# Small experts as sides of two-block units in a top-4-of-32 expert layer

### Which function is being tuned?

```
logits = h @ router_w + router_b            # h: 1024 rows of 1024
top_logit, top_idx = top_k(logits, 4); gates = softmax(top_logit)
for each expert e of 32, for its rows:
    hu  = rows @ w1[e] + b1[e]               # 1024 -> 2048
    glu = min(hu[:, :1024], 7); lin = clip(hu[:, 1024:], -7, 7)
    act = glu * sigmoid(1.702 * glu) * (lin + 1)
    y[row] += gate * (act @ w2[e] + b2[e])   # 1024 -> 1024
```

### What does the change do?

An expert with 1 to 32 rows (expert 0 excepted) gets no unit of its own where a two-block unit is to be had: it is multiplied as the side of one, behind the unit's own last product. The two-block units are taken in order of the experts, at most all but one of them, and as many as there are such small experts; the rest of each expert's rows are cut into units of one block (128 rows). So a two-block unit in the loop always has a side. The last unit keeps its body for two blocks. A side's weights are loaded as a step of their own: the loops of units and of loads have different counts, and tables give each unit its first load step and the number of sides before it. The tables are rebuilt: 9 rows of 63 units, made by chains of small operations on VectorE and small products on TensorE in `route`; `add_last` of the last two tiles moves behind them on VectorE.

In a side, POOL loads its list of 32 places, gathers 32 rows, and later scatters 32 rows. TensorE turns the rows (8 small products), multiplies them by the raw fp32 pieces on four column groups, each group a quarter of the contraction, folds the four partial sums by a product with stacked identities, and likewise for the down products. High and low parts of the side's weights are not made. The parts of pieces 12 to 14 move from the unit's end into the side.

```diff
-UNITS = NE + TOPK * SEQ // CAP
+SMALL = 32
+BLOCKS = SEQ // P
+UNITS = (TOPK * SEQ + NE * (P - 1)) // P
...
+            for at, row in ((U_EXPERT, None), (U_SIZE, 4), (U_LIST, 6), (U_STEP, 8), (U_SIDES, 7)):
+                for i in range(BLOCKS):
+                    unit_row(at, i, ids if row is None else eight[:, row, i:i + 1], mine[:, i, :])
...
             last_rows(LT - 1)
-            pe.wait_ge(S["unit_step"], 2)
-            pe.matmul(pl[0:1, 0:4 * UNITS], ones[0:NE, 0:1], units[:].rearrange("e a u -> e (a u)"), start=True, stop=True).then_inc(S["counted"], 1)
+            pe.wait_ge(S["unit_step"], 4)
...
+            c.link(v.scalar_tensor_tensor(pairs_all, doubles_all, -1.0, smalls_all, ALU.add, ALU.min))
...
+            c.link(v.scalar_tensor_tensor(merged, merged, 0.0, doubles, ALU.max, ALU.min))
+            c.link(v.scalar_tensor_tensor(left, merged, float(-CAP), rows, ALU.mult, ALU.add))
...
-            with sp.Fori(0, before_last) as u:
-                en = expert_of(sp, u + 1)
+            with sp.Fori(0, loads) as u:
+                en = loaded_of(sp, u + 1)
...
                 with g.If(cnt > P):
-                    scatter(2)
+                    sides = sides_of(g, u)
...
+                    g.indirect_dma_start(side_rows, None, dram["v_rows"], bass.IndirectOffsetOnAxis(ap=side_idx[0:SMALL, 0:1], axis=0),
+                                         bounds_check=SEQ - 1, oob_is_err=False).then_inc(S["side_gath"], 16)
+                    rows_ready()
+                    for b in range(NB):
+                        scatter(b, S["main_out"], 16)
...
                 down(10)
-                down(11)
+                if nb == 1:
+                    down(11)
+                else:
+                    side = Side(u, step, base)
+                    side.turn()
+                    down(11)
+                    side.products()
...
+                def up(self, g):
+                    out = acc[g // 2][:, g % 2, :]
+                    if g == 2:
+                        pe.wait_ge(S["y_taken"], self.u * 2 + 1)
+                    for n in range(2):
+                        i = 2 * g + n
+                        self.loaded(i)
+                        for k in range(KH):
+                            mm = pe.matmul(out[k * SMALL:(k + 1) * SMALL, :], side_x[:, n * KH + k, :], raw[i][:, k * 512:(k + 1) * 512], start=(n == 0), stop=(n == 1))
+                        mm.then_inc(S["piece_done"], 1)
+
+                def fold(self, g):
+                    pe.wait_ge(S["side_copied"], self.sides * COPIED + SUM_COPIED[g])
+                    for c in range(4):
+                        at = (g // 2 * 4 + c) * SMALL
+                        mm = pe.matmul(tb[g % 2][:, at:at + SMALL], side_part[g % 2][:, c * P:(c + 1) * P], stack[:], start=True, stop=True)
+                    mm.then_inc(S["side_multiplied"], 1)
+
+                def products(self):
+                    pe.wait_ge(S["side_copied"], self.sides * COPIED + ROWS_COPIED)
+                    self.up(0)
+                    self.up(1)
+                    self.fold(0)
+                    self.up(2)
+                    self.fold(1)
+                    self.up(3)
+                    self.fold(2)
+                    self.fold(3)
+                    pe.wait_ge(S["side_stepped"], self.sides * STEPPED + GATED)
...
+                    for i in range(8, PIECES):
+                        self.loaded(i)
+                        for k in range(2):
+                            for j in range(2):
+                                q = (2 * k + j) * SMALL
+                                mm = pe.matmul(out[q:q + SMALL, :], side_a[:, 2 * (i - 8) + k, :], raw[i][:, k * D + j * 512:k * D + (j + 1) * 512], start=(i == 8), stop=(i == PIECES - 1))
+                        mm.then_inc(S["piece_done"], 1)
+                    pe.wait_ge(S["side_copied"], self.sides * COPIED + SUM_COPIED[4])
+                    for j in range(2):
+                        pe.matmul(acc[2][0:SMALL, 1 - j, :], sel[:, j, :], side_part[0], start=True, stop=True).then_inc(S["side_multiplied"], 1)
...
+                for n in range(4):
+                    side_sum(n, acc[n // 2][:, n % 2, :])
+                high(12, step, nb)
+                act.wait_ge(S["side_stepped"], sides * STEPPED + GLU_BOUND)
+                act.activation(side_glu, side_glu, ACT.Gelu_apprx_sigmoid).then_inc(S["side_copied"], 1)
+                high(13, step, nb)
+                side_sum(4, acc[2][:, 0, :])
+                high(14, step, nb)
...
+                if nb == 2:
+                    v.wait_ge(S["scattered"], u * (16 * NB))
                 gated(0)
...
+                rest(12, u)
+                rest(13, u)
+                for j in range(2):
+                    at = slice(j * 512, (j + 1) * 512)
+                    v.wait_ge(S["side_multiplied"], sides * MULTIPLIED + WEIGHED[j])
+                    v.scalar_tensor_tensor(side_rows[:, at], acc[2][0:SMALL, 1 - j, :], side_list[0:SMALL, 1:2], g2[0:SMALL, at], ALU.mult, ALU.mult).then_inc(S["side_stepped"], 1)
+                v.sem_inc(S["sides"], 1)
+                rest(14, u)
```

More of the change, by code:

```diff
@@ L2366, in _ @@
             v.tensor_tensor(lists[:], listed, offsets, ALU.add).then_inc(S["list_made"], 1)
-            low_gates(LT - 1)
[L2368 to L2382, removed]
@@ L2383, in _ @@
-            for j in range(1, PARTS):
-                c.did(v.scalar_tensor_tensor(units[:, 1, :], mine[:, j, :], more[:, 1, j:j + 1], units[:, 1, :], ALU.mult, ALU.add))
-                c.link(v.scalar_tensor_tensor(units[:, 3, :], mine[:, j, :], begin_all[:, j:j + 1], units[:, 3, :], ALU.mult, ALU.add))
+            v.wait_ge(S["counted"], 2)
+            c.link(v.tensor_copy(num[:, 3:7], pl[0:NE, 0:4]))
+            c.link(v.scalar_tensor_tensor(pairs_all, doubles_all, -1.0, smalls_all, ALU.add, ALU.min))
@@ L2621, in _ @@
                 cnt = count_of(g, u)
-                g.wait_ge(S["scattered"], u * (16 * NB))
-                g.wait_ge(S["y_taken"], u * 2 + 2)
-                g.wait_ge(S["now_ready"], u + 1)
-                alone(g, S["g_passed"])
-                def scatter(nb):
-                    for b in range(nb):
-                        n = 1 if b < nb - 1 else 1 + NB - nb
-                        g.indirect_dma_start(dram["sum"], bass.IndirectOffsetOnAxis(ap=idx_now[:, b:b + 1], axis=0), yo[:, b, :], None,
-                                             compute_op=ALU.add).then_inc(S["scattered"], 16 * n)
@@ L2634, in _, with rows_ready, scatter @@
-                with g.If(cnt > P):
-                    scatter(2)
+                def rows_ready():
+                    g.wait_ge(S["scattered"], u * (16 * NB))
+                    g.wait_ge(S["y_taken"], u * 2 + 2)
+                    g.wait_ge(S["now_ready"], u + 1)
+                    alone(g, S["g_passed"])
+                def scatter(b, done, n):
+                    g.indirect_dma_start(dram["sum"], bass.IndirectOffsetOnAxis(ap=idx_now[:, b:b + 1], axis=0), yo[:, b, :], None,
+                                         compute_op=ALU.add).then_inc(done, n)
@@ L2675, in _, with unit @@
                 turn(xg[0], r, r % 2).then_inc(S["turned"], 1)
-            def unit(u, nb, last=False):
+            def unit(u, step, nb, last=False):
                 base = u * GROUPS + FIRST
@@ L2785, in unit @@
                 up(3)
+                pe.wait_ge(S["sides"], step + 1)
                 up(4)
@@ L2884, in unit @@
                 act_part(0)
-                high(9, u)
+                high(9, step, nb)
                 swished(1)
```

284 lines of the change are left out of this document (225 added, 59 removed).

### Where does the old version spend its time?

The page is one execution under the profiler, slowest core; times in us unless marked ns, Lnnn a source line. Parts: engine busy times, 40 slices in busy tenths (PEclk is TensorE's granted clock), DMA queues, the critical chain, the costliest instruction groups (busy, mean ns, idle before and its releaser), DMA issues.

```text
span 2636.5 us, 45872 instructions
## 1 busy us (share of the span) xinstructions
PE 2537.0 (96%) x16403; PEld 2199.9 (83%) x16404; DVE 1941.6 (74%) x2379; ACT 1445.9 (55%) x1622; POOL 558.6 (21%) x468
## 2 busy tenths in 40 slices
PE   6999988999897999999999999999999999999998
PEld 4897777878786888888988989899989898898887
DVE  4337788566777886999879687866676678967696
ACT  5446656314433765777557465644464456746564
POOL 0035574303124111122212021101111111201111
PEclk9999999999997999999999999999999999999999
DMA  7121111262345997999879797866696688969793
GB/s 283 37 90 56 34 43 59 103 234 100 94 111 200 386 344 228 380 378 377 294 259 380 250 310 276 289 214 215 191 310 209 217 295 286 379 211 309 233 357 147
DMA packets 273544, 604.38 MB, mean 229 GB/s; under 512 B 21756, under 2 KB 53028, under 8 KB 272336
## 3 DMA queue, kind: packets, MB, share of 16 engines
q1 hardware_dynamic: 253136, 559.66, 59.2%
q0 software_dynamic: 20320, 43.51, 7.3%
HBM read 580.12 MB, written 46.97 MB: 238 GB/s over the span
## 4 chain that ended last, share of the span: by engine, by line
PE 61%; DMA 2%; issue 2%; DVE 1%; ACT 1%; POOL 0%; ACTq 0%; DVEq 0%; POOLq 0%; another core or an unknown queue 0%
PE e_acc L2693 12%; PE e_acc L2695 12%; PE e_acc L2694 12%; PE e_acc L2720 8%; PE e_acc L2723 8%; PE e_acc L2721 7%; DMA list_now<-lists 2%; PE e_tb L2670 2%; PE e_acc L2702 1%; DVE e_slot_r L2927 1%; ACT L2871 0%; POOL sum L2631 0%; DVE yo L3032 0%; ACT e_xhi L2834 0%; ACTq L2531 0%
## 5 line engine op out<-in xcount | busy, mean ns | idle before, releaser
L2830 ACT ACTIVATE whi<-e_slot 128x2048 fp32r<-128x2048 f32 x296 | 567.4, 1918 | 450.8 <-PE e_acc L2723 319.7
L2927 DVE TENSOR_TENSOR e_slot_r<-e_slot,whi 128x2048 fp32r<-128x2048 f32 x296 | 672.4, 2286 | 132.2 <-ACT whi L2830 132.2
L2720 PE MATMUL e_acc<-e_xhi,whi 128*128 128x256 f32 x1664 | 398.8, 282 | 4.3 <-ACT e_xhi L2834 4.3
L2830 ACT ACTIVATE whi<-slot 128x2048 fp32r<-128x2048 f32 x145 | 277.7, 1915 | 191.5 <-PE e_acc L2695 191.5
L2927 DVE TENSOR_TENSOR slot_r<-slot,whi 128x2048 fp32r<-128x2048 f32 x148 | 337.1, 2279 | 19.3 <-ACT whi L2830 19.3
L2693 PE MATMUL e_acc<-whi,e_ahi 128*128 128x512 f32 x800 | 320.6, 401 | 0.0
L2720 PEld LDWEIGHTS e_acc<-e_xhi,whi 128*128 128x128 f32 x1664 | 313.2, 188 | 7.4 <-ACT e_xhi L2834 7.4
L2631 POOL DMA_INDIRECT sum<-yo,e_idx_now x48 | 110.8, 2308 | 961.0 <-issue 481.3
L2695 PE MATMUL e_acc<-whi,e_alo 128*128 128x512 f32 x800 | 313.1, 391 | 0.0
L2694 PE MATMUL e_acc<-e_slot_r,e_ahi 128*128 128x512 f32 x800 | 311.0, 389 | 0.0
L2693 PE MATMUL e_acc<-whi,e_xhi 128*128 128x512 f32 x768 | 304.1, 396 | 0.9 <-DVE e_slot_r L2927 0.4
(11 more groups left out here) (474 smaller groups left out, 4884.8 us busy)
## 6 DMA issues: line engine op xcount, KB each, us to landing
e_slot<-in_w SPq DMA_DIRECT2D x296, 1024.0 KB, 8.6
slot<-in_w SPq DMA_DIRECT2D x148, 1024.0 KB, 7.4
slot<-in_w_ada SPq DMA_DIRECT2D x24, 512.0 KB, 5.1
slot<-in_w_in SPq DMA_DIRECT2D x9, 1024.0 KB, 8.9
wa<-in_w_ada SPq DMA_DIRECT2D x8, 1024.0 KB, 17.3
slot<-in_w_in SPq DMA_DIRECT2D x12, 512.0 KB, 4.2
xt<-in_x SPq DMA_DIRECT2D x8, 512.0 KB, 15.1
rv<-in_w_ada SPq DMA_DIRECT2D x8, 512.0 KB, 6.7
```

The source lines that it names most:

```text
L2720: pe.matmul(out[:, c, :], whi[i % RING][:, w], xhi[:, kk, :], start=first, stop=False, skip_group_check=True)
L2830: act.activation(whi[i % RING][:], raw[i % PIECES][:], ACT.Copy).then_inc(S["whi_made"], 1)
L2927: v.tensor_tensor(wlo[i % PIECES][:], raw[i % PIECES][:], whi[i % RING][:].bitcast(F32), ALU.subtract).then_inc(S["wlo_made"], 1)
```

### How long did it take before?

| | us |
|---|---|
| median of 3 runs | 2640.11 (2637.82 to 2643.88) |
| profiled execution | 2638.31 |
| its span, first to last instruction | 2636.5 |
| mean granted TensorE clock | 0.983 |

### What happened to the run time?

Change in run time: -0.97%.

The changed kernel takes 2613.2 us (median of 3 runs, 2609.18 to 2617.39) against 2640.11: ratio 0.9903, 95% interval [0.9887, 0.9919], 26.9 us faster. The forecast was 2599, in the right direction and 14 us too low. The profiled execution is the slowest of the three, 2617.39 us with a span of 2615.6; by profiled executions the gain is 20.9 us, where the sum had 39.6.

A forecast was written before the change was run, and what follows sets the result against it. TensorE, busy 96%, was taken as the bound. Units -245.1, sides +184, weights +3, tables +17 and stage start +1.5 gave -39.6 against the profiled 2638.3: 2599 us, forecast 2565 to 2630 (0.64).

The forecast's parts named there:

- The units: Expert stage: eight one-block units less (-286.5), four splits (+5.6), expert 31's extra unit (+35.8); -245.1 us without the sides.
- The side's own chain: TensorE in a side: 19.7 us of work plus waits, 22.3, and 0.7 for hops: 23.0 us a side, +184.
- The weights ... I take +3: Weight loads in sides and the last 14 one-block units: lead shrinks to about 5 us; +3, between 0 and 28.
- The tables: Table chain on VectorE, then TensorE's small products, ahead of the expert stage: +17 us, between +4 and +24.
- Rival 1: TensorE's clock falls in the side: +10 us a side, 2679 us; its whole work doubled, 2757; chance 0.13.
- Rival 2: Weights bind: last 14 units 36.5 to 38 us each, 2606 to 2627; sign: ACT's high part awaiting DMA; chance 0.10.
- Rival 3: Side's chain between engines longer (hops 0.5 us, weights late ahead of the gelu): 28 us a side, 2639; chance 0.08.
- Rival 4: More is hidden: 18.5 us a side and tables at +4, 2550 us; chance 0.05.
- The packing rule: Skill's 3.07 times for four packed tiles: a side's weight piece 1.2 us instead of 1.0, +18 us, 2617.
- The sum: Against the profiled 2638.3 us: -245.1 + 184 + 3 + 17 + 1.5 = -39.6, giving 2599 us.

The follow-up runs named there:

- The two runs on the terms: Changed kernel with side limit 0 rows, so no sides: 2713.7 us, 1.0296; changed kernel with the last expert's 174 rows whole in the last unit: 2572.7 us, 0.9758.
- VectorE's copy and five and three spare products: Changed kernel with the copy for a side's last two products on VectorE, not ScalarE, and unread products filling TensorE's two waits: 2609.4 us, 0.9903.

### Why was the prediction right or wrong?

**The units: right.** -245.1 was eight one-block units less, four splits, one unit more. The two runs on the terms gave 104 us for the sides where 105 was worked out from the trace after, and 38 (interval some 32 to 44) for the extra unit, put at 35.8. The forecast's own terms for the sides are 8 x (3 x 35.81 - 70.2 - 23.0) = 114; what is missing there are the dearer sides, below. The pace of a one-block unit is 35.95, not 35.81, which is 3.5 us over the loop; the run without sides, which waits nowhere, has it too, so it belongs to the unit and not to late weights. What in the unit takes the 0.14 wasn't tried.

**The side's own chain: right in sum.** With the scatter held and nothing else changed a side is 23.0, the forecast's number. Its parts were off in both directions: a piece takes 0.91, not 1.0, so the wait of the down products ends 12.7 and not 13.65 after the first up product; the stop ahead of the last two products is 0.8; the rest is hops, and the clock in three of the eight sides, 6.8 us in sum, which the forecast had at nothing. That 23.0 is met so closely is in part luck.

**The step that failed: "The weights ... I take +3", with the two-block unit's scatter in no sum of transfers.** The side was seen to release twelve pieces in 18 us with the lead shrinking to about 5 us (the 5 without a working), but what else uses the DMA engines in those 18 us was not counted. The scatter's landing came in only as something that a gate waits for. It is 10.9 us in flight, and for six of them the weights get 88 GB/s where 378 was put: the lead became a lack, 5.28 us of waiting for the second piece. The late weights cost 24.5 - 23.0 = 1.5 us a side, 12 in all, and holding the scatter gives 12 in time. They first showed as a wait for ScalarE's copy; that was the symptom. The trace before had the sign, in the stretch of one-block units of the earlier trace rows: a scatter of one block issued at 1072.54 and 10.1 us in flight, the window of 1080 to 1082 and its two queues.

```profile
1080.00:1082.00 2.00, 2.00 (x11) 1.63 (x10) 1.84 (x3) 1.27 (x1) 0.00 (x0) 1.00 1.05 242
```

```profile
q0 software_dynamic: 80, 0.32, 79.8%
q1 hardware_dynamic: 87, 0.16, 24.9%
```

**The tables: mis-sized, +12.5 for +17.** VectorE's chain starts with the same copy at 829.55 (824.75 before) and the stage's end is at 857.38 (840.07): 27.8 against 15.3. The row products took the 0.11 us per instruction; the last sum ended 852.4 - 829.55 = 22.9 after the chain's start, where 851.5 - 824.75 = 26.8 was put. The stages ahead, which the change doesn't touch, were 4.8 us later in this profiled execution, so the date alone looks like +17.

**Rival 1** happened in six of eight sides, but small: 11.9 us of lost clock in sum, of which, with the late weights as they were, 2.4 us of the loop came back. **Rival 2** is out as it was put, but its sign showed. 49 one-block units in a row run at 35.95 with no wait on TensorE. Behind the sides, though, the last 13 distances between turns are 36.3 in the changed kernel (+4.8 in all, where rival 2 put 36.5 to 38 each), and in 2054 to 2520 ScalarE's high part waits for its transfers:

```profile
ACT whi L3002 <- DMA slot<-in_w: 15.0, 12, 2.7
```

In the same stretch of the run with the hold alone these waits are 15.5 us in 12 and the distances still 36.3, although a side is 23.0 there; with the scatter left out they are 8.5 us in seven and 36.1; without sides there are none. So this part hangs on the sides and on that scatter, held or not, and not on the lateness within a side. What carries it into these units was not tried. **Rival 3** had late weights hold up ScalarE, but at the wrong link: the piece ahead of the gelu was there at 1060.88, the one behind it was not. **Rival 4** did not come: a side took 24.5, not 18.5, and the tables +12.5, not +4.

**The packing rule.** Four products on four column groups take 0.91 us a piece; the last two, on one group, 1.90, that is 0.95 each. Four go in the time of one. The Trainium skill, in "TensorE: Matmul & The Clock Gate", Part 3 (Packing small matmuls), has 3.07 times for four tiles packed by rows, which made an estimated 1.2 a piece and 2617; for these column groups the trace does not bear it out, and that 2617 lies nearer the result is luck. Where the tiling changes no gap shows in the rows: the fold at 1054.45 starts inside the end of the products ahead, 1054.52. But that end is modelled, so a short drain is not excluded.

**The sum**, against the profiled execution: -39.6, sides +12, tables -4.5, pace of the one-block units +3.5, last stretch +4.8 less the +3 taken for it and the sides, stages ahead +4.8, last unit +1.4 (89.6 from its turn at 2525.96 to the end, 88.25 before): -20.6, for a measured -20.9. Nearly all the misses cost time; of these terms only the tables took less than was put. The 4.8 of the stages ahead are not the change's, so the 14 us by which the medians miss the forecast are the fairer figure.

### What carries over to other kernels?

Before pricing a stretch that uses up its operands faster than the rest, list every transfer in flight there and the rate that the rows show by queue, not in total; a scatter of other work can take most of the DMA engines' time while every compute engine looks innocent. When a wait is named for an engine, look at what stands ahead in that engine's stream: if removing the wait moves it to the next unit, the cause is further up. A spare product in a wait is a cheap test of whether the clock matters, and says by itself how much.

### Of the hardware, not expected

- Two indirect scatters with add into memory, 128 rows of 4 KB each, were 10.9 us in flight, and for six of these the DMA engines, at full share, moved 242 to 251 GB/s in place of 385 to 410, of which the loads of weights got 88: 78% of the engines' time went to 0.94 MB of the scatter. The dip is in all eight sides, and gone where the scatter was left out.
- The granted clock fell in stretches that each cost 1.7 us of clock (3.4 in one side of the changed kernel), in or behind waits of 1.5 to 3.6 us; two sides with waits of 1.46 and 3.2 us showed none, and why those were spared stays open. With the waits filled down to 0.2 and 0.85 us in the mean it fell in none of eight sides. With VectorE's copy and five and three spare products it fell in three, each time behind a wait of 2.2 to 2.7 us at the next unit's products.
